# Splitting the history before its norm is known, in an 8-core hybrid decoder step

## The edit

The history is multiplied by the norm's weight alone, split, and only then are its squares summed, in `hist_part`. The 1/rms of each history token (`h_rstd`, a buffer of its own; `rcol` holds it turned, tokens on partitions) is applied to the products: to `fa` by VectorE as it leaves PSUM, with the sigmoid then done by ScalarE in SBUF; to `ia` and `vb` in ScalarE's copy out of PSUM; to `kb` through its per-token weight `wsc`; to the gate rows in `rows_calc`. GpSimd no longer makes low parts. The two halves of the history are issued behind weight units 3 and 5 and no longer behind 2 and 3. Parts 0 to 3 stand after unit cc 0 in the list, parts 4 to 7 and the norm after xc 1.

```diff
--- before.py
+++ after.py
@@ -103,19 +103,20 @@
         units.append((name,) + idx)
         items.append(("unit", len(units) - 1))
 
-    items += [("warm", 0), ("own_norm",), ("warm", 1), ("hist_sq", 0)]
-    unit("gd", 0)
-    unit("ad", 0)
-    items.append(("hist_sq", 1))
-    unit("gd", 1)
-    unit("ad", 1)
+    items += [("warm", 0), ("own_norm",), ("warm", 1)]
+    for name in ("gd", "ad"):
+        unit(name, 0)
+    for name in ("gd", "ad"):
+        unit(name, 1)
     unit("cc", 0)
+    items += [("hist_part", k) for k in range(KT // 2)]
+    unit("xc", 0)
+    unit("cc", 1)
+    unit("xc", 1)
+    items += [("hist_part", k) for k in range(KT // 2, KT)]
     items += [("hist_norm",), ("rows_w",)]
-    parts = [("hist_part", k) for k in range(KT)]
-    for name, p, n in (("xc", 0, 1), ("cc", 1, 1), ("xc", 1, 2), ("bc", 0, 2), ("bc", 1, 2)):
-        items += parts[0:n]
-        parts = parts[n:]
-        unit(name, p)
+    unit("bc", 0)
+    unit("bc", 1)
     items += [("split", 0), ("lower_bounds",)]
     unit("fa", 0)
     unit("fa", 1)
@@ -243,10 +244,7 @@
         e_d = sb(top, "e_d", [P, FT, ED])
         e_c = sb(top, "e_c", [P, FT, EC])
         y_d = sb(top, "y_d", [P, FT, TX])
-        sgd = sb(top, "sgd", [P, 2, TX])
-        ccs = sb(top, "ccs", [P, 2, TC])
         bcs = sb(top, "bcs", [P, FT, T])
-        ysh = sb(top, "ysh", [P, FT, YC])
         o_c = sb(top, "o_c", [P, FT, T])
         o_d = sb(top, "o_d", [P, FT, T])
         ps = top.enter_context(nc.psum_tensor("ps", [P, 8, 512], F32))
@@ -268,6 +266,12 @@
             kd = sb(st, "kd", [P, 2, 512])
             wif = sb(st, "wif", [P, KT, 64])
             wif2 = sb(st, "wif2", [P, KT, P], F32R)
+            rcol = sb(st, "rcol", [P, NH, H])
+            with ExitStack() as conv:
+                sgd = sb(conv, "sgd", [P, 2, TX])
+                ccs = sb(conv, "ccs", [P, 2, TC])
+                ysh = sb(conv, "ysh", [P, FT, YC])
+            h_rstd = sb(st, "h_rstd", [P, HIST])
 
         with ExitStack() as st:
             xo = sb(st, "xo", [P, KT, TX])
@@ -282,7 +286,6 @@
             r_f = sb(st, "r_f", [H, RT])
             pad = sb(st, "pad", [H, HIST])
         lnq = vt[:, :, :].rearrange("p a n -> p (a n)")[:, 0:FT * TX].rearrange("p (t n) -> p t n", t=FT)
-        hist_rstd = dec[:, 3, :]
         kw = dec[:, :, :].rearrange("p h n -> p (h n)").rearrange("p (t n) -> p t n", t=NH)
 
         with ExitStack() as st:
@@ -354,13 +357,8 @@
 
             eng.wait_ge(sem("side_done"), SIDE[it] + 1)
 
-        def low_sem(k):
-
-            return ("hist_lo_dve" if k % 2 else "hist_lo_pool")
-
         def wait_hist_lo(eng):
-            eng.wait_ge(sem("hist_lo_dve"), KT // 2)
-            eng.wait_ge(sem("hist_lo_pool"), KT // 2)
+            eng.wait_ge(sem("hist_lo"), KT)
 
         def wait_hist_over(eng):
 
@@ -386,15 +384,12 @@
             for j in range(2):
                 k = slice(j * KT // 2, (j + 1) * KT // 2)
                 sp.dma_start(xo[:, k, :], a["x_own"][:, k, :]).then_inc(sem(f"x_in{j}"), 16)
-            n_first = 0
-            for j, n in enumerate((3, 4)):
+            for j, units in enumerate((range(0, 4), range(4, 6))):
                 k = slice(j * KT // 2, (j + 1) * KT // 2)
-                for u in range(n_first, n):
+                for u in units:
                     load_unit(u)
-                n_first = n
                 sp.dma_start(xh_raw[:, k, :], a["x_hist"][:, k, :]).then_inc(sem(f"xh_in{j}"), 16)
-            for u in range(4, 7):
-                load_unit(u)
+            load_unit(6)
             for dst, name, s in ((lvf[:, :, :], "levels", "lvl_in"), (wif[:, :, :], "w_if", "wif_in"),
                                  (rowc[:, :], "rowc", "rows_in"), (bias[:, :], "bias", "rows_in"),
                                  (m0[:, :], "m0", "rows_in"), (pad[:, :], "pad", "rows_in"),
@@ -521,7 +516,8 @@
                 elif kind == "rows_cols":
                     pe.wait_ge(sem("rows_act"), 2)
                     for t in range(NH):
-                        mm = pe.transpose(ps[:, 6, t * H:(t + 1) * H], hc[0:H, t * P:(t + 1) * P], ident[0:H, 0:H])
+                        pe.transpose(ps[:, 6, t * H:(t + 1) * H], hc[0:H, t * P:(t + 1) * P], ident[0:H, 0:H])
+                        mm = pe.transpose(ps[:, 7, t * H:(t + 1) * H], h_rstd[0:H, t * P:(t + 1) * P], ident[0:H, 0:H])
                     side_done(it, mm)
                 elif kind == "fa_hist":
                     _, b, half = it
@@ -787,18 +783,18 @@
                 elif kind == "lower_bounds":
                     act.wait_ge(sem("lb_max"), 1)
                     act.activation(lbt[:, 1, :], lbt[:, 0, :], ACT.Exp).then_inc(sem("lb_exp"), 1)
-                elif kind == "hist_sq":
-                    act.wait_ge(sem(f"xh_in{it[1]}"), 16)
-                    for k in range(it[1] * KT // 2, (it[1] + 1) * KT // 2):
-                        if k >= 2:
-                            act.wait_ge(sem("hist_added"), k - 1)
-                        act.activation(dec[:, k % 2, :], xh_raw[:, k, :], ACT.Square).then_inc(sem("hist_sq"), 1)
                 elif kind == "hist_norm":
                     wait_freed(it)
-                    root(hist_rstd, "hist_root")
+                    root(h_rstd[:, :], "hist_root")
                 elif kind == "hist_part":
-                    act.wait_ge(sem("hist_h"), it[1] + 1)
-                    copy(xh_hi[:, it[1], :], dec[:, it[1] % 3, :]).then_inc(sem("hist_hi"), 1)
+                    k = it[1]
+                    act.wait_ge(sem(f"xh_in{k // (KT // 2)}"), 16)
+                    if k == 0:
+                        act.wait_ge(sem("con_in"), 32)
+                    copy(xh_hi[:, k, :], xh_raw[:, k, :], scale=pcol("norm_mix", k)).then_inc(sem("hist_hi"), 1)
+                    if k >= 2:
+                        act.wait_ge(sem("hist_added"), k - 1)
+                    act.activation(dec[:, k % 2, :], xh_raw[:, k, :], ACT.Square).then_inc(sem("hist_sq"), 1)
                 elif kind == "rows_w":
                     act.wait_ge(sem("wif_in"), 16)
                     copy(wif2[:, :, 0:64], wif[:, :, :]).then_inc(sem("wif_hi"), 1)
@@ -843,16 +839,17 @@
                         act.activation(floor_row[:, :], m_row[:, :], ACT.Exp, scale=-1.0).then_inc(sem("rows_act"), 1)
                 elif kind == "fa_hist":
                     _, b, half = it
-                    wait_job(act, it)
-                    if b == 0 and half == 0:
-                        wait_hist_lo(act)
-                    evac(it, act.activation(dec[:, b, half * HF:(half + 1) * HF], bank(JOB[it])[:, 0:HF], ACT.Sigmoid))
+                    wait_evac(act, it)
+                    part = dec[:, b, half * HF:(half + 1) * HF]
+                    act.activation(part, part, ACT.Sigmoid).then_inc(sem("fa_sig"), 1)
                 elif kind == "tile" and it[1] == "ia":
                     t = it[2]
                     wait_job(act, it)
+                    if t == 0:
+                        wait_freed(("rows_cols",))
                     if t >= 2:
                         act.wait_ge(sem("s_summed"), t - 1)
-                    evac(it, copy(vt[:, t % 2, :], bank(JOB[it])))
+                    evac(it, copy(vt[:, t % 2, :], bank(JOB[it]), scale=rcol[:, t, 0:1]))
                 elif kind == "tile" and it[1] == "vb":
                     t = it[2]
                     wait_job(act, it)
@@ -860,7 +857,8 @@
                         act.wait_ge(sem("ones_col"), 1)
                     if t >= 2:
                         act.wait_ge(sem("c_summed"), t - 1)
-                    evac(it, copy(va[:, t % 2, :, 0:P], bank(JOB[it]).rearrange("p (h n) -> p h n", h=H)))
+                    evac(it, copy(va[:, t % 2, :, 0:P], bank(JOB[it]).rearrange("p (h n) -> p h n", h=H),
+                                  scale=rcol[:, t, 0:1]))
                 elif kind == "ln_mean":
                     wait_freed(it)
                     act.wait_ge(sem("s_summed"), NH)
@@ -922,11 +920,6 @@
             pool.wait_ge(sem("lvl_in"), 16)
             pool.tensor_copy(lvm[:, :, :], lvf[:, :, :]).then_inc(sem("lvl_copied"), 1)
 
-            for k in range(0, KT, 2):
-                pool.wait_ge(sem("hist_hi"), k + 1)
-                pool.tensor_tensor(xh_lo[:, k, :], dec[:, k % 3, :], xh_hi[:, k, :].bitcast(F32), ALU.subtract) \
-                    .then_inc(sem(low_sem(k)), 1)
-
             pool.wait_ge(sem("rows_act"), 3)
             pool.memset(va[:, :, :, P:P + 1], 1.0).then_inc(sem("ones_col"), 1)
             wait_hist_over(pool)
@@ -1059,11 +1052,14 @@
                         wait_evac(dve, r)
                     dve.wait_ge(sem("rows_in"), 64)
                     dve.wait_ge(sem("low_zero"), 1)
-                    stt(r_i[:, :], r_i[:, :], bias[:, 0:1], c, ALU.add, ALU.add)
-                    link(stt(r_f[:, :], r_f[:, :], bias[:, 1:2], e, ALU.add, ALU.add))
-
-                    tt(r_i[:, h], r_i[:, h], pad[:, :], ALU.add)
```

(56 more changed lines are left out.)

## What the kernel has to compute

```python
def rms_norm(x, g):
    xf = x.astype(jnp.float32)
    y = xf * lax.rsqrt(jnp.mean(xf * xf, axis=-1, keepdims=True) + EPS)
    return (y * g.astype(jnp.float32)).astype(x.dtype)

proj = rms_norm(x, norm_mix) @ w_in
forget = lb + (1.0 - lb) * sigmoid(fa)          # HGRN2 decay; k_a = 1 - forget, v_a = ia
i_pre = igb + i_bias
log_fb = log_sigmoid(fgb + f_bias)              # mLSTM gates; k_b = kb, v_b = vb
```

## Baseline

| | |
|---|---|
| median of 3 runs | 602.16 us (591.71 to 616.3) |
| profiled execution, slowest core | span 592.8 us |
| spans of the 8 cores | 582.5 to 592.8 us, granted clock 0.973 to 0.983 |
| PE / PEld / DVE / ACT / POOL busy | 555.9 / 523.2 / 234.7 / 117.2 / 10.4 us |
| DMA | 99.59 MB, mean 168 GB/s |
| 0 to 15, 15 to 30, 30 to 45, 45 to 60, 60 to 75 us: PE busy | 5.84, 14.79, 11.69, 15.00, 11.35 us |

### Profiler output for the unedited kernel

One profiled execution on the slowest core, in us unless ns is written; L12 is line 12 of the kernel. 1 busy time (PEld: TensorE's weight loads), 2 busy tenths in 40 slices (PEclk: granted clock), 3 DMA queues, 4 the chain that ended last, 5 costly groups with the idle time before them and its releaser, 6 DMA issues.

```text
span 592.8 us, 9107 instructions; the slowest of 8 cores (582.5 to 592.8 us)
## 1 busy us (share of the span) xinstructions
PE 555.9 (94%) x3967; PEld 523.2 (88%) x3967; DVE 234.7 (40%) x501; ACT 117.2 (20%) x204; POOL 10.4 (2%) x14
## 2 busy tenths in 40 slices
PE   3979799999999999999999999999999659999995
PEld 3979789998889889889999999999999659999995
DVE  3349866687787616000322221436432101111113
ACT  2342566330112114101310100311001101100000
POOL 0002400000000000000000000000000000000000
PEclk9989999999999999999999999979999969999998
DMA  8999430003003000200975664527999988868881
GB/s 245 329 316 325 149 143 0 1 1 142 1 1 117 27 1 28 115 1 9 286 245 201 218 243 151 192 107 226 272 284 275 134 264 276 287 218 285 280 266 60
DMA packets 18447, 99.59 MB, mean 168 GB/s; under 512 B 2780, under 2 KB 5984, under 8 KB 7144
## 3 DMA queue, kind: packets, MB, share of 16 engines
q1 hardware_dynamic: 18120, 98.73, 53.1%
q10 hardware_dynamic: 288, 0.29, 0.2%
HBM read 96.71 MB, written 2.30 MB: 167 GB/s over the span
## 4 chain that ended last, share of the span: by engine, by line
PE 83%; DMA 9%; DVE 5%; ACT 1%; SPq 1%; issue 1%; DVEq 0%; ACTq 0%
PE ps L455 32%; PE ps L693 9%; PE ps L461 9%; PE ps L463 9%; PE ps L462 9%; DMA w_raw<-in_wts 8%; PE ps L672 5%; DVE dec L950 1%; PE ps L585 1%; DVE xh_lo L947 1%; DMA par<-in_par 1%; PE ps L560 1%; PE ps L572 1%; DVE dec L1221 1%; SPq L374 1%; PE ps L511 1%
## 5 line engine op out<-in xcount | busy, mean ns | idle before, releaser
L455 PE MATMUL ps<-ho,w_raw 128*128 128x136 f32 (+2 forms) x1344 | 170.0, 286 | 4.7 <-DMA w_raw<-in_wts 3.5
L455 PEld LDWEIGHTS ps<-ho,w_raw 128*128 128x128 f32 x1344 | 165.7, 193 | 6.9 <-DMA w_raw<-in_wts 4.0
L455 PE MATMUL ps<-hm,w_raw 128*128 128x136 f32 x512 | 62.1, 285 | 12.7 <-DMA w_raw<-in_wts 12.7
L455 PEld LDWEIGHTS ps<-hm,w_raw 128*128 128x128 f32 x512 | 61.7, 196 | 12.9 <-DMA w_raw<-in_wts 12.9
L461 PE MATMUL ps<-w_hi,xh_hi 128*128 128x512 f32 x168 | 67.0, 399 | 0.0
L463 PE MATMUL ps<-w_hi,xh_lo 128*128 128x512 f32 x168 | 65.6, 390 | 0.0
L462 PE MATMUL ps<-w_lo,xh_hi 128*128 128x512 f32 x168 | 65.4, 389 | 0.0
L693 PE MATMUL ps<-u_t,w_raw 128*128 128x136 f32 x512 | 60.0, 279 | 0.8 <-DMA w_raw<-in_wts 0.8
L693 PEld LDWEIGHTS ps<-u_t,w_raw 128*128 128x128 f32 x512 | 59.6, 190 | 1.2 <-issue 1.2
L463 PEld LDWEIGHTS ps<-w_hi,xh_lo 128*128 128x128 f32 x168 | 31.5, 188 | 6.8
L462 PEld LDWEIGHTS ps<-w_lo,xh_hi 128*128 128x128 f32 x168 | 31.6, 188 | 6.1
(11 more groups left out here) (300 smaller groups left out, 574.5 us busy)
## 6 DMA issues: line engine op xcount, KB each, us to landing
w_raw<-in_wts SPq DMA_DIRECT2D x86, 1024.0 KB, 6.7
xh_raw<-in_x_hist SPq DMA_DIRECT2D x2, 1792.0 KB, 24.1
xo<-in_x_own SPq DMA_DIRECT2D x2, 332.0 KB, 5.0
x<-in_x_own SPq DMA_DIRECT2D x1, 544.0 KB, 10.0
lvf<-in_levels SPq DMA_DIRECT2D x1, 448.0 KB, 16.1
out_y<-x SPq DMA_DIRECT2D x2, 204.0 KB
out_conf<-e_d SPq DMA_DIRECT2D x1, 392.0 KB
out_short<-e_c SPq DMA_DIRECT2D x1, 280.0 KB
```

What stands on the lines that cost most here:

```text
L455: mm = pe.matmul(bank(JOB[it])[:, x * n:(x + 1) * n], w[:, k, x * P:(x + 1) * P], src[:, k, 0:n], start=k == 0, stop=k == nk - 1)
```

## On the chip

New time over old: 1.0391, so slower.

The changed kernel took 615.9 us (median of 5 runs, 608.23 to 621.77), the kernel before 613.32 us (median of 5 runs, 591.71 to 657.31). The ratio is 1.0391, 95% interval 1.0254 to 1.0528: slower. The lowest times, 608.23 and 591.71 us, are 16.5 us or 2.8% apart. In many executions of either kernel some cores had a mean granted TensorE clock near 0.93 or lower in place of 0.97 to 0.98 and took longer, so what follows is read on cores with a mean clock of 0.965 or more, here called counted cores.

What follows compares the result with a forecast made beforehand. TensorE bounds the kernel up to about 72 us, with two holes. The terms 5.5, 4.5, 2 and 2 us make about 14 us; runs near 592 to 602 us give 606 to 616, named 611, range 599 to 624.

Steps and rivals of the forecast that it cites:

- The hole at the norm: At the history norm's matmul after xc 1, TensorE waits 8 to 10 us for the last sum; 5 to 6 lost.
- the first hole: TensorE's 3.3 us wait for the fifth unit's weights, removed since these now go ahead of the second history half.
- the four later parts: Second four parts of the history split, after the xc and cc evictions: run from 51 to about 61 us.
- the clock: TensorE's clock is slower for some us behind the hole at the history norm; 2 us in the sum.
- GpSimd and the reciprocal out of the way: Ahead of the history product, the change takes square root, reciprocal and GpSimd out of the way of the split.
- The decays behind the sixth product: In the fa stage, the first decay follows the sixth product's eviction, 5 us later; 4 to 5 us become a wait.
- the longer row arithmetic: In the stage after the history product, about three more passes of 1.1 us and a later start: another 2 us.
- The number named: Time of the whole changed kernel: 611 us, range 599 to 624, from runs near 592 to 602 us.

## Afterwards

### Why the prediction was right in direction and in most of its mechanism, and wrong in size

**The main cause.** The change is slower because of where its work stands in each engine's program order, and hardly because of the work. The history norm stood ahead of the two bc units, whose products don't need it, and behind four parts of the split that VectorE could only begin once xc 1 was evicted: TensorE waited 9.0 us there on all eight cores. With only the norm moved behind bc 1 the wait fell to 1.6 us, and the median span of a core from 602.6 to 593.2 us. The rest lay between the first fa product and the first ia tile, 54.2 us against 47.3 us before. With the norm and the decays moved, and the row arithmetic too, that became 49.0 us. Over all its executions that kernel's median core (of those with a mean granted clock of 0.965 or more, here and below) took 587.2 us, against 585.8 us for the kernel before on the same chip and 602.4 us for the change, with the deferred arithmetic untouched. Of the 16 us some 15 are thus order. What stays is 1.4 us. Between the first fa product and the first ia tile 1.7 us are still missing there, of which 1.1 us is that VectorE's evictions of the fa products put the decays 5.2 us and not 4.75 us apart.

**The hole at the norm: foreseen, its size right, its price too low.** The prediction said that TensorE would stand 8 to 10 us at the norm's product; it stood 9.0 us. But it put the start of the gate rows near 78 us, a loss of 5 to 6 us, and the loss was 8.5 us (81.9 against 73.4 us, medians of eight cores). The step that failed is the claim that the change removes the first hole, 3.3 us for the fifth unit's weights. The hole was moved: TensorE waited 3.4 to 7.1 us in all ahead of cc 1 and xc 1. With the loads of before put back in the changed kernel, the wait ahead of cc 0 returned (3.0 and 3.3 us on two cores), the waits further on shrank to 1.2 us and none, and the gate rows began at 81.0 and 81.6 us, much as without it. The same bytes lie ahead of the weights of xc 1 in either order, and TensorE met them there. So xc 1 was done later than reckoned, and the four later parts, put at 51 to 61 us, ended at 66.3 us on the slowest core. The second part of the miss is the clock, for which the sum had 2 us in all: the norm's product took 3.3 us against 1.67 us behind the wait of 9.0 us, and on five of eight cores xc 1 took 5.8 to 7.1 us for a unit of 3.75 us behind its wait for weights. With the norm moved its product took 1.74 us.

**GpSimd and the reciprocal out of the way: true, but the change itself put a longer wait in that place.** The wait of up to 3.7 us for the last low part did go. No kernel with the deferred arithmetic shows it. With the parts, the norm and the loads in their old places and the deferred arithmetic kept, the gate rows began 2.0 us and the first fa product 3.4 us earlier than in the kernel before; the slower stage behind took that back.

**The decays behind the sixth product: real, but not alone.** The prediction said that the first decay must now wait for VectorE's eviction of the sixth fa product, which would push the low part of the ia weights back. It gave 4 to 5 us for this and 2 us for the longer row arithmetic. The sum of 6.5 us is near the measured 6.9 us; the split doesn't fit the runs. With only the decays moved ahead of that product, the distance from the first fa product to the first ia tile fell from 54.2 to 52.5 us, and TensorE's wait for the low part of the ia weights from 4.6 us to 2.1 to 3.7 us. Behind the named cause stood the other one: ScalarE's row exponents, which the first decay also waits for. They came late because the row arithmetic stood behind the eviction of the first fa product and had more passes. Only with that moved too did the distance fall to 49.0 us. The two constraints overlap, so their prices can't be added; that the sum came out near is luck.

**The sum and the number named.** The terms came to about 14 us. The change costs 16.3 us by the median core over all executions and 16.5 us between the lowest times (608.23 against 591.71 us); the two traces alone show 12.7 us by the median core and 13.6 us by the slowest (606.4 against 592.8 us). The number named, 611 us, stands only 9 us above the median of 602.16 us that it was read against, 1.5%; the measured ratio is 3.9%, 2.5 to 5.3%. Here the last step failed: 14 us were added to a range of base times from 592 to 602 us, so that scatter of the base ate a third of the price. A sum from the trace belongs on one base, that of a run like the profiled one. Why the ratio of 3.9% is above the 2.8% of the lowest times is not settled by these five times of each kernel.

**What came back later.** The first `up` product began 15.7 us late and the first `down` product 12.9 us late. Between the two the median fell from 73.3 to 70.0 us, and TensorE's longest wait for weights there from 11.1 to 8.0 us (medians of eight cores). The prediction had no such term. No run isolated the return. But the profiled execution of the kernel before was 3.8 us longer than the median of its others (589.9 against 586.1 us), while that of the changed kernel was not (602.6 against 602.4 us), so the return may be a long wait in that one execution and no effect of the change. Its cause stays open.

### What to carry to other kernels

Where all engines walk one list, an item's place is a price of its own: for each moved item ask which engine will reach it first, what it then waits for, and which items behind it would not have had to. A load that is moved ahead of another may only move a wait, as it did here, where the bytes ahead of the next units stayed the same. One profiled execution is one sample: here that of the kernel before was 3.8 us long, as much as one of the effects that the traces seemed to show. And when a wait is put down to one cause, look for the constraint that stands right behind it before giving the whole price to the first.

### What the runs showed of the hardware

The low part of a history tile, a pass with two SBUF inputs of 896 columns, took VectorE 1.88 to 2.02 us in the kernel before, each partly beside a GpSimd pass of 2.1 to 2.4 us over the same tiles:

```profile
53.47 2.43 POOL L927 TENSOR_TENSOR xh_lo<-dec,xh_hi 128x896 fp32r<-128x896 f32 x1 [8.58 <-ACT xh_hi L708]
54.97 1.88 DVE L947 TENSOR_TENSOR xh_lo<-dec,xh_hi 128x896 fp32r<-128x896 f32 x1 [1.02 <-ACT xh_hi L708]
```

In the changed kernel, with GpSimd idle, the pass (now a SCALAR_TENSOR_TENSOR) took 1.15 us, save once on the slowest core:

```profile
42.75 1.16 POOL L921 CAST lvm<-lvf 128x896 uint8<-128x896 f32 x1 [41.67 <-DMA lvf<-in_levels]
43.03 1.82 DVE L943 SCALAR_TENSOR_TENSOR xh_lo<-xh_raw,par,xh_hi 128x896 fp32r<-128x896 f32 x1
```

That is the one pass that began while GpSimd worked. The same stands on seven of the eight cores, once each: the two-input pass that began during the cast took 1.82 us, whether it was this one (1.15 us otherwise) or the sum of squares (1.08 us otherwise):

```profile
43.21 1.05 POOL L921 CAST lvm<-lvf 128x896 uint8<-128x896 f32 x1 [42.13 <-DMA lvf<-in_levels]
43.39 1.82 DVE L940 TENSOR_TENSOR dec<-dec 128x896 f32<-128x896 f32 x1
```

On the eighth core VectorE's pass began 0.03 us ahead of the cast; there VectorE's passes kept their length, and the cast took 2.90 us and not 0.96 to 1.62 us:

```profile
42.88 1.15 DVE L943 SCALAR_TENSOR_TENSOR xh_lo<-xh_raw,par,xh_hi 128x896 fp32r<-128x896 f32 x1
42.91 2.90 POOL L921 CAST lvm<-lvf 128x896 uint8<-128x896 f32 x1 [41.83 <-DMA lvf<-in_levels]
43.94 1.08 DVE L940 TENSOR_TENSOR dec<-dec 128x896 f32<-128x896 f32 x1
```

The Trainium skill ("GPSIMD Engine Reference", section Specifications) says that GpSimd shares its SBUF interfaces with VectorE and contends with VectorE instructions that have two SBUF inputs; these rows agree. Work that was handed to GpSimd to relieve VectorE was thus paid for on VectorE, here with an estimated 0.7 to 0.9 us a pass (1.82 to 2.02 us less 1.15 us).

TensorE's clock fell to half behind waits as short as 1.0 us. On the slowest core TensorE waited 1.01 us for the turned rows, did 14 products of 4 columns, and 1.5 us after it was back at the fa matmuls of 448 columns these came at steps of 0.37 us and not of 0.20 us, for 3.3 us (granted clock 0.50 from 121.4 to 124.7 us). On three other cores the same wait of 1.0 us cost nothing of this kind, nor did one of 0.6 us on a fourth: 53.4 to 53.5 us to the first ia tile on these, against 55.0 us on the other four.
